# The order of TensorE's products in a recurrence window, and of a norm's roots

## The edit

In a window of the recurrence, TensorE transposes the keys and betas (`kb_mm`) before the two products Z and Zt, where it did so after them; and it issues the next window's first scores before the W product (`w_mm`), where it did so after it. VectorE makes the r operand of the next window (`operands_r`) behind the eviction of Z4, where it did so between the scans and the state step 2; it signals it by a semaphore of its own, `r_ready`, for which TensorE waits ahead of the last inverse product and the turned scores. The count of extra matmuls before the second RWKV layer goes from 38 to 68. In the norm, logarithm and exponential are done piece by piece, with a drain between them, where all logarithms came before all exponentials.

```diff
     def scalar_roots(self, act):
-        act.wait_ge(self.sums, len(CHUNKS))
         for a, b in self.pieces:
-            self.nc.scalar.activation(self.k.acc[:, a:b], self.k.psf[:, 3 * BANK + a:3 * BANK + b], ACT.Ln, bias=self.k.eps, scale=1.0 / D)
-        act.drain()
-        for a, b in self.pieces:
+            act.wait_ge(self.sums, len(CHUNKS))
             rstd = self.k.acc[:, a:b]
+            self.nc.scalar.activation(rstd, self.k.psf[:, 3 * BANK + a:3 * BANK + b], ACT.Ln, bias=self.k.eps, scale=1.0 / D)
+            act.drain()
             self.nc.scalar.activation(rstd, rstd, ACT.Exp, scale=-0.5).then_inc(self.root, 1)
...
-LOOP_FILL, LOOP_HOLDS = (77, 38), (0, 3)
+LOOP_FILL, LOOP_HOLDS = (77, 68), (0, 3)
...
-                pe.wait_ge(di_ev, it + 1)
-                pe.wait_ge(m4_ev, it + 1)
-                hold(k, pe)
-                product(low[0], A0, NT, 4).then_inc(z_mm, 1)
-                product(low[1], NT, A0, 4).then_inc(zt_mm, 1)
-
                 pe.wait_ge(m3_ev, it + 1)
                 for n, kind in enumerate((KH_, BH_)):
...
                 last.then_inc(kb_mm, 1)
+
+                pe.wait_ge(di_ev, it + 1)
+                pe.wait_ge(m4_ev, it + 1)
+                hold(k, pe)
+                product(low[0], A0, NT, 4).then_inc(z_mm, 1)
+                product(low[1], NT, A0, 4).then_inc(zt_mm, 1)
...
                 product(low[1], Yb, F, 6).then_inc(f4_mm, 1)
 
+                pe.wait_ge(yz4_ev, it + 1)
+                pe.wait_ge(kk_ready, scored + 2)
+                hold(k, pe)
+                first_scores()
                 pe.wait_ge(kv_ev, it + 1)
                 hold(k, pe)
...
                 last.then_inc(w_mm, 1)
-                pe.wait_ge(yz4_ev, it + 1)
-                pe.wait_ge(kk_ready, scored + 2)
-                hold(k, pe)
-                first_scores()
                 pe.wait_ge(f4_ev, it + 1)
+                pe.wait_ge(r_ready, scored + 2)
                 hold(k, pe)
                 product(low[2], Ya, F, 7).then_inc(f5_mm, 1)
                 turned_scores()
...
-                pe.wait_ge(kk_ready, e * (NW2 + 1) + 1)
+                pe.wait_ge(r_ready, e * (NW2 + 1) + 1)
...
             def operands_r(e, n):
-                dve.wait_ge(decays, e * NW2 + (n + 1))
-                if n or e:
-                    dve.wait_ge(r_kept, e * NW2 + n)
-                hold(k, dve)
                 V.tensor_tensor(ops[:, R_], raw[:, 0], both(r_, n), ALU.mult)
+                dve.drain().then_inc(r_ready, 1)
...
-                    if more:
-                        operands_r(e, n + 1)
                     step(late, it, 2)
...
                         dve.sem_inc(kk_ready, 1)
+                        dve.sem_inc(r_ready, 1)
                     dve.wait_ge(f3_mm, it)
                     dve.wait_ge(z4_mm, it)
                     hold(k, dve)
                     eyed(Ya, low[0]).then_inc(yz4_ev, 1)
                     if more:
+                        operands_r(e, n + 1)
                         mask_scores(e, n + 1)
...
                 operands_beta(e, 0)
-                operands_r(e, 0)
                 operands_kk(e, 0)
                 variance(e, VAR_BANK)
+                operands_r(e, 0)
```

More of the change, by code:

```diff
@@ L1861, in rwkv_recur @@
         y_copied = sem("y_copied", 1)
-        cum_ready, decays, betas_ready, keys_ready, kk_ready, ops_ready, r_kept, v_kept = (sem(n) for n in
-            ("cum_ready", "decays", "betas_ready", "keys_ready", "kk_ready", "ops_ready", "r_kept", "v_kept"))
+        cum_ready, decays, betas_ready, keys_ready, kk_ready, r_ready, ops_ready, r_kept, v_kept = (sem(n) for n in
+            ("cum_ready", "decays", "betas_ready", "keys_ready", "kk_ready", "r_ready", "ops_ready", "r_kept", "v_kept"))
         (x_mm, xt_mm, x2_mm, x2t_mm, x4_mm, f1_mm, m_mm, f2_mm, kv_mm, di_mm, kb_mm, z_mm, zt_mm, w_mm, z2_mm, z2t_mm,
```

## The program it belongs to

```python
def _rms_norm(x, g):
    xf = x.astype(F32)
    y = xf * lax.rsqrt(jnp.mean(xf * xf, axis=-1, keepdims=True) + NORM_EPS)
    return (y * g.astype(F32)).astype(x.dtype)

def _rwkv7_step(state, inp):
    r, w, k, v, kk, a = inp
    sa = jnp.einsum("dbhvk,dbhk->dbhv", state, kk)
    state = (state * w[..., None, :] - sa[..., None] * (kk * a)[..., None, :]
             + v[..., None] * k[..., None, :])
    return state, jnp.einsum("dbhvk,dbhk->dbhv", state, r)
...
    # in the mixer: both directions, 16 heads of 64 channels, scanned over the tokens
    _, y = lax.scan(_rwkv7_step, s0, (shared(r), to_scan(decay), to_scan(k_dir),
                                      shared(v), shared(kk), to_scan(iclr)))
# in each layer
        hx = _rms_norm(x, norm_g[i]) * (1.0 + scale_x) + shift_x
        hc = _rms_norm(ctx, norm_g[i]) * (1.0 + scale_c) + shift_c
```

## Baseline

| | |
|---|---|
| time, median of 3 (lowest to highest) | 6608.51 us (6608.26 to 6615.7) |
| profiled execution, its own time | 6608.51 us |
| span of the profile | 6606.5 us |
| mean granted TensorE clock | 0.927 of full speed |
| PE busy | 5690.4 us (86%), 89,710 instructions |
| DVE busy | 2908.2 us (44%) |
| ACT busy | 2204.8 us (33%) |
| POOL busy | 1881.7 us (28%) |

### Its profile

One profiled execution on the slowest core, in us unless ns is written; L12 is line 12 of the kernel. 1 busy time (PEld: TensorE's weight loads), 2 busy tenths in 40 slices (PEclk: granted clock), 3 DMA queues, 4 the chain that ended last, 5 costly groups with the idle time before them and its releaser, 6 DMA issues. The chain is left out here.

```text
span 6606.5 us, 207655 instructions
## 1 busy us (share of the span) xinstructions
PE 5690.4 (86%) x89710; PEld 3854.6 (58%) x89710; DVE 2908.2 (44%) x6257; ACT 2204.8 (33%) x3679; POOL 1881.7 (28%) x2010
## 2 busy tenths in 40 slices
PE   5999888888888899977788895598999888888888
PEld 4555577777775455444554454444454577777773
DVE  7100266665662233145544467522300466565551
ACT  3000255555552212133322132211100355555550
POOL 4452144444441336000002631000000244444440
PEclk8999899999998999988899998799999899999998
DMA  3222101000002222132212237522112100001002
GB/s 127 102 90 84 44 31 39 31 31 31 31 31 74 108 97 77 46 85 63 64 42 101 92 96 99 124 71 85 65 70 74 37 31 31 31 31 44 31 30 80
DMA packets 191162, 420.38 MB, mean 64 GB/s; under 512 B 23968, under 2 KB 107808, under 8 KB 190752
## 3 DMA queue, kind: packets, MB, share of 16 engines
q1 hardware_dynamic: 156000, 318.38, 16.3%
q10 hardware_dynamic: 34752, 96.51, 3.7%
HBM read 308.94 MB, written 105.87 MB: 63 GB/s over the span
## 5 line engine op out<-in xcount | busy, mean ns | idle before, releaser
L383 PE MATMUL ps<-arena 128*128 128x512 f32 x4544 | 1686.7, 533 | 49.2 <-ACT arena L337 12.6
L383 PEld LDWEIGHTS ps<-arena 128*128 128x128 f32 x4544 | 863.2, 190 | 868.3 <-issue 816.7
L1950 PE MATMUL ps<-arena 64*64 64x64 f32 x35840 | 750.2, 225 | 169.5 <-issue 69.8
L158 POOL TENSOR_TENSOR arena<-arena 128x512 f32<-128x512 f32 (+1 forms) x360 | 334.9, 946 | 1692.0 <-DMA arena<-w_mod 1681.8
L1950 PEld LDWEIGHTS ps<-arena 64*64 64x64 f32 x35840 | 651.9, 138 | 241.0 <-issue 231.3
L2319 ACT COPY arena<-ps 128x512 f32<-128x512 f32 (+1 forms) x880 | 535.6, 627 | 251.8 <-PE ps L1950 197.7
L2474 POOL TENSOR_TENSOR arena<-arena 128x256 f32<-128x256 f32 (+1 forms) x320 | 289.1, 911 | 614.5 <-ACT arena L2323 273.4
L567 PE MATMUL ps<-arena 128*128 128x512 f32 (+1 forms) x1152 | 424.3, 528 | 12.5 <-ACT arena L337 12.5
L161 POOL TENSOR_TENSOR arena<-arena 128x256 f32<-128x256 f32 (+2 forms) x504 | 383.2, 772 | 52.0 <-issue 2.1
L2394 POOL MEMSET arena<- 128x1280 f32 (+5 forms) x30 | 19.3, 698 | 1329.5 <-POOLq L88 1329.5
L1725 ACT COPY arena<-ps 128x1280 f32<-128x1280 f32 (+1 forms) x64 | 75.0, 1172 | 964.4 <-PE ps L383 749.0
(11 more groups left out here) (268 smaller groups left out, 10114.7 us busy)
## 6 DMA issues: line engine op xcount, KB each, us to landing
arena<-proj SPq DMA_DIRECT2D x152, 640.0 KB, 5.0
proj<-arena ACTq DMA_DIRECT2D x80, 640.0 KB, 3.9
arena<-w_mod SPq DMA_DIRECT2D x96, 512.0 KB, 8.0
arena<-rw_w SPq DMA_DIRECT2D x68, 512.0 KB, 3.6
xres<-arena ACTq DMA_DIRECT2D x24, 640.0 KB, 6.8
arena<-na_w_in SPq DMA_DIRECT2D x24, 512.0 KB, 4.0
arena<-x SPq DMA_DIRECT2D x16, 640.0 KB, 6.7
arena<-xres SPq DMA_DIRECT2D x16, 640.0 KB, 6.8
```

The lines of the kernel that those rows point to most:

```text
L158: self.nc.gpsimd.tensor_tensor(out, strip[:, c:c + n, :], self.k.cond[:, c:c + n, s:s + 1].to_broadcast([P, n, P]), ALU.mult)
L383: last = nc.tensor.matmul(k.ps[:, 3 * u + n, 0:b - a], w[:, c * P:(c + 1) * P], src[:, c, a:b], start=(c == 0), stop=(c == KT - 1))
L1950: last = PE.matmul(part_of(out, dst, hh, g, d), part(l, src, hh, g, d), rhs, start=True, stop=True)
```

## Expected

The prediction took TensorE to bound the recurrence's window, about 22.6 us long and run 80 times. It summed 6608.5 + 43 - 8 + 20 = 6663 and predicted 6660 us, between 6618 and 6690.

## Timing with the edit

The edit cost 5.4% of the run time.

The kernel after took 6967.06 us (median of 4 runs, 6949.81 to 6972.94) against 6608.39 us before: a ratio of 1.0539, with a 95% interval of 1.0516 to 1.0561. It is slower by about 359 us, where 52 were forecast. The profiled execution took 6965.92 us; the granted TensorE clock was 0.922.

What follows compares the result with a forecast made beforehand.

Steps and rivals of the forecast that it cites:

- a term counted as nothing: Extra matmuls ahead of the second RWKV layer: shifts only second-layer code, 0 us, some 20 us uncertainty from fetch stalls.
- The first scores ahead of W: Recurrence window: scores wait for VectorE's Z4 eviction, gap 0.17 to about 0.8 us; +0.6 in 64 windows, +0.3 in 16, +43.
- The r operand: VectorE's r operand leaves the state-step stretch, where TensorE set the pace; nothing more gained, no term in the sum.
- The transposes ahead of the Z products: Recurrence window: fill a 0.27 us gap, but ScalarE's negations start about 0.5 us later; 0.1 us per window gained, -8 us.
- The norm: Logarithm and exponential alternating over three pieces: six table loads instead of two, 5.1 us per layer, four times, +20 us.

## Review

### Why the prediction was wrong

**The main cause was a term counted as nothing.** The forecast said that the count of extra matmuls ahead of the second RWKV layer "shifts only second-layer code" and gave it 0, with 20 us of uncertainty for fetch stalls. It cost about 273 of the 359 us (ratio 1.0539 less 1.0126, times 6608). With only this number put back from 68 to 38 the changed kernel took 6676.01 us instead of 6967.06; with only this number changed from 38 to 68 the old kernel took 6893.17 us in one run, where it takes 6589.85 on that chip. The number decides whether TensorE's loop over the windows keeps its code: at 38 and 102 the instruction queue moved 259 or 260 packets, at 68 it moved 548. The 288 more lie in the second layer's windows, on average 9 packets and 8.9 us for each of the 32 times that the loop turns back.

The profile before held a hint. The kernel has a count of extra matmuls that only places code, and the trace showed 69.8 us of idle time marked "issue" on the inverse products, and about ten instruction packets wherever a tile's preparation was run. In the second RWKV layer's first window behind each such preparation the Z products stood still for 2.3 to 2.8 us with no other engine involved. The forecast left all this to its 20 us of uncertainty and did not ask what keeps such stops out of the other windows.

That it is the place and not the amount is shown by a count of 102 in the old kernel: with 64 more than 38, and 34 more than 68, the loop again loads nothing within a tile, and one run took 6611.41 us. The Trainium skill, "Runtime: NRT & Kernel Launch", section "Instruction fetch mechanics", tells of a store of 2048 instructions for TensorE, refilled in blocks of 16 KiB or 256 instructions, and of a taken branch that forces a fetch when its target "isn't in the current 2-page window". The trace agrees with the block, by its packets of 16.4 KB. It does not agree with the window of two: a window of the recurrence has 1760 recorded matmuls and weight loads of TensorE, almost seven of the Trainium skill's blocks, and yet with 38 extra matmuls the turn back brought packets only where a tile's preparation was run (71 in the second layer's 39 windows). By the Trainium skill's figures, as an estimate, a loop that with its waits comes to a little over seven blocks touches eight or nine of them, by where it starts, and only eight can be held; 64 extra matmuls, of four recorded instructions each, would move it by exactly one block. This fits the nine packets a turn and the return at 102. No run shows where the loop's code starts, so how the place acts stays an estimate, and where the edge lies between 38 and 68 was not tried.

**The first scores ahead of W: right, with the wait too small.** The forecast had TensorE wait about 0.8 us instead of 0.17 for VectorE's eviction of Z4, with nothing to absorb it, and counted 43 us. With 38 extra matmuls and the r operand in its old place, TensorE waited 88.3 us there in 80 windows, 1.10 us each. Putting W back in front of the scores took the ratio from 1.0058 to 0.9977, about 53 us, with an uncertainty of some 14 us by the intervals of the two ratios, so 43 is not excluded. Some of the longer wait was absorbed after all: 26.7 us of it came back as other waits of the inverse products. What the forecast had too small is the kk operand ahead of the eviction: in one window of the changed kernel it took 1.14 us where it had taken 0.69. GpSimd's key product ran beside it: before, that began 0.64 us ahead of the transposes that the kk operand waits for (1023.10 against 1023.74), after 0.55 us behind them (1025.99 against 1025.44).

**The r operand: the step that failed in the new order itself.** The forecast asked only what its departure freed, and that TensorE set the pace there. It did not ask what stood beside it at its new place. In windows 2 and 3 of a tile GpSimd runs an operation on 1280 columns (3.52 us in window 2), and in window 2 the r operand took 3.26 us beside it where it took 0.69 before; the last inverse product now waits for it. With 38 extra matmuls in both, putting the operand back took the kernel from 6676.01 to 6629.04 us: 47 us. The Trainium skill, "SBUF — State Buffer", section "Who interferes with whom", says that a VectorE instruction with two SBUF inputs contends with a GpSimd instruction that reads SBUF; the trace agrees with 3.26 against 0.69 us.

**The transposes ahead of the Z products: the gain is not shown.** The forecast counted 0.1 us less in a window, -8 us in all. With the r operand and W put back and 38 extra matmuls, the kernel ran at 0.9977 of the time before, though it still has the piecewise norm, and its 39 windows took 1171.3 and 1168.4 us in the two layers, before 1183.5 and 1187.4. But windows 2 to 4 of a tile took 22.92, 23.19 and 22.56 us, where the kernel before took 22.62, 22.75 and 22.48: slightly longer, not shorter. The saving is in window 0, which holds the tile's preparation: about 3 us each, 2.45 of it less busy time of TensorE for the same products, at a granted clock of 0.90 instead of 0.86. Such a saving came without any new order, too: in the old kernel with 68 extra matmuls, window 0 took 61.05 us at 0.89 in the second layer, where the windows load code, and 63.26 at 0.87 in the first. What raised the clock in the changed kernel was not taken apart.

**The norm: the loads as forecast, their price smaller and not settled.** The forecast gave it 5.1 us in each of four layers, 20 us. Six table loads of 1.28 us instead of two put the last layer's modulation 5.7 us later (10.10 us from the first logarithm to the modulation, before 4.44). TensorE's wait behind it grew by 5.7 us in the second layer (12.5 to 18.2) and 5.8 in the third (12.6 to 18.4). In the two RWKV layers less is left of it: from the first logarithm to the extra matmuls the last layer took 575.7 us instead of 572.5, and the first layer reached its extra matmuls no later (750.9 us instead of 753.4). In the last layer a part is taken up by ScalarE's wait for VectorE ahead of the second piece, which fell from 4.52 to 2.04 us. These rows make it at most about 15 us (5.7, 5.8 and 3.2). It may be less: from the third norm's first logarithm to the fourth's, four runs that have the new norm took 1042.9 to 1045.5 us, and the kernel before took 1042.7. No run had the norm changed alone.

The parts by ratio: 273 us for the place of the loop, 45 for the r operand, 53 for the scores ahead of W, and -15 for all that is left. They are differences along one chain of runs and add up to 356 us by construction; by the intervals of the ratios each is uncertain by roughly 8 to 20 us. Without the loading the changed kernel was about 83 us slower (ratio 1.0126), against 52 forecast. That this is not farther off is partly luck: the r operand's cost, counted as nothing, was partly offset by the preparation's saving, which was not forecast.

### What to carry to other kernels

When a change touches anything that places code ahead of a large loop, first ask whether the loop still keeps its code, and look at the instruction queue's packets inside the loop and at idle time marked "issue" in the middle of a group of instructions. Test it by changing the placing number alone, in both kernels, before blaming the order of the work. A time that falls after a reordering is looked for in the windows where the reordering acts: here those grew, and the saving lay elsewhere. An operation that is moved on VectorE is costed by what GpSimd does beside its new place, not by its own time at the old one; and a product put ahead of another is priced by which of their inputs comes last.

### What the runs showed of the hardware

- One and the same loop of TensorE, the second RWKV layer's 40 windows with 1760 recorded matmuls and weight loads each, ran without loading code or loaded about nine packets of 16.4 KB at every turn, depending on whether 38 or 102 matmuls stood in front of it, or 68. A turn with loading took 8.9 us longer.
- Where the loop loads its code, the granted clock was lower. TensorE stood idle there in gaps of up to 5.4 us, and the mean was 0.89 against 0.94 (before) and 0.96 (changed kernel, 38 extra matmuls), between its levels of 1.2 and 2.4 GHz. Of the 283.8 us that loading cost the changed kernel in these 39 windows, 96.5 are longer busy time of TensorE for the same products (1099.48 against 1003.00 us) and 187.3 are idle time.
- GpSimd's operation on 1280 columns stretched a VectorE operation beside it from 0.69 to 3.26 us, but the one on 256 columns that started later in it only from 0.42 to 1.20.
